# A streamed transformer layer: single-unit loads for the last 40 weight units, and attention keys projected with the weights held in the array

**Trace summary.** One profiled execution on the slowest core, in us unless ns is written; L12 is line 12 of the kernel. 1 busy time (PEld: TensorE's weight loads), 2 busy tenths in 40 slices (PEclk: granted clock), 3 DMA queues, 4 the chain that ended last, 5 costly groups with the idle time before them and its releaser, 6 DMA issues.

```text
span 908.9 us, 10762 instructions; the slowest of 8 cores (895.6 to 908.9 us)
## 1 busy us (share of the span) xinstructions
PE 737.5 (81%) x3869; PEld 287.5 (32%) x3869; DVE 186.6 (21%) x516; ACT 86.1 (9%) x207; POOL 6.6 (1%) x21
## 2 busy tenths in 40 slices
PE   4889989999999999869778777687777777665564
PEld 2333345644333334523222222222222222110122
DVE  0540133422221112021110322222222122000001
ACT  2010012311111000011000110000000000000000
POOL 1000000000000000000000000000000000000000
PEclk9988878888999999888899799989999889656667
DMA  8999999997899999999999999999999999998995
GB/s 279 340 343 349 344 328 336 340 343 222 260 335 344 344 336 345 343 345 342 329 345 344 340 346 345 344 340 340 343 342 343 344 337 349 339 343 309 337 344 205
DMA packets 22740, 300.48 MB, mean 331 GB/s; under 512 B 2758, under 2 KB 3210, under 8 KB 4370
## 3 DMA queue, kind: packets, MB, share of 16 engines
q1 hardware_dynamic: 21760, 298.87, 96.6%
q10 hardware_dynamic: 930, 0.93, 0.4%
HBM read 299.52 MB, written 0.26 MB: 330 GB/s over the span
## 4 chain that ended last, share of the span: by engine, by line
DMA 49%; PE 46%; DVE 2%; issue 1%; SPq 1%; ACT 1%; POOL 0%; POOLq 0%; DVEq 0%; ACTq 0%
DMA raw<-w 49%; PE ps_acc L986 27%; PE ps_fold L1051 4%; PE ps_x L997 3%; PE ps_x L1145 3%; PE ps_x L1115 2%; PE ps_x L1015 2%; PE ps_acc L980 2%; PE ps_x L1159 1%; DVE keys L806 0%; PE ps_x L1179 0%; PE ps_x L1170 0%; PE ps_x L1123 0%; DVE folded_in L726 0%; SPq L436 0%
## 5 line engine op out<-in xcount | busy, mean ns | idle before, releaser
L986 PE MATMUL ps_acc<-raw,op_x 128*34 128x512 f32 x1280 | 333.6, 659 | 78.2 <-DMA raw<-w 71.6
L986 PEld LDWEIGHTS ps_acc<-raw,op_x 128*34 128x34 f32 x1280 | 76.4, 119 | 268.8 <-issue 266.6
L726 DVE COPY folded_in<-ps_acc 34x512 f32<-34x512 f32 (+2 forms) x59 | 39.9, 676 | 361.9 <-PE ps_acc L986 260.4
L983 PE MATMUL ps_acc<-raw,g_op 128*32 128x512 f32 x264 | 54.1, 950 | 40.4 <-DMA raw<-w 40.4
L1051 PEld LDWEIGHTS ps_fold<-fold_two,folded_in 128*128 128x128 f32 x416 | 56.3, 210 | 52.0 <-issue 51.8
L528 ACT COPY folded_in<-ps_acc 34x512 f32<-34x512 f32 (+2 forms) x59 | 33.3, 565 | 403.8 <-PE ps_acc L986 302.6
L986 PE MATMUL ps_acc<-raw,op_b 128*34 128x512 f32 x256 | 62.1, 621 | 10.3 <-DMA raw<-w 8.9
L1051 PE MATMUL ps_fold<-fold_two,folded_in 128*128 128x34 f32 x416 | 62.1, 297 | 1.3 <-DVE folded_in L726 1.3
L986 PE MATMUL ps_acc<-raw,op_a 128*34 128x512 f32 x128 | 34.9, 697 | 10.0 <-DVE op_a L904 6.5
L980 PE MATMUL ps_acc<-raw,p_x 128*34 128x256 f32 x256 | 32.0, 403 | 4.2 <-DMA raw<-w 2.6
L983 PEld LDWEIGHTS ps_acc<-raw,g_op 128*32 128x32 f32 x264 | 9.8, 141 | 77.3 <-issue 77.1
(11 more groups left out here) (196 smaller groups left out, 376.9 us busy)
## 6 DMA issues: line engine op xcount, KB each, us to landing
raw<-w SPq DMA_DIRECT2D x138, 2048.0 KB, 27.4
raw<-w SPq DMA_DIRECT2D x3, 1024.0 KB, 8.8
xn<-x_feature SPq DMA_DIRECT2D x4, 640.0 KB, 14.0
x_tok<-x_token SPq DMA_DIRECT2D x1, 2048.0 KB, 35.0
raw<-w SPq DMA_DIRECT2D x2, 512.0 KB, 10.2
x_own<-x_own SPq DMA_DIRECT2D x1, 272.0 KB, 4.6
params<-params ACTq DMA_DIRECT2D x1, 265.0 KB, 4.8
w_gate<-w_gate ACTq DMA_DIRECT2D x1, 256.0 KB
```

The source lines that it names most:

```text
L726: nc.vector.tensor_copy(folded_in[64:64 + r, n % 2, 0:width], ps_acc[n % 2][64:64 + r, 0:width]).then_inc(evac_down, 1)
L983: last = nc.tensor.matmul(acc[OWN * kk:OWN * (kk + 1), :], g_op[:, k, :], w_k, start=(q_ == 0), stop=(q_ == per - 1))
L986: last = nc.tensor.matmul(acc[64 * half:64 * half + NQ, :], operand[name][:, k, :], w_k, start=(k < 2), stop=(k >= KT - 2))
```

**Starting point.**

| | before |
|---|---|
| time, two runs | 912.8 and 928.58 us |
| profiled execution: its time | 910.44 us |
| profiled execution: span of core 0, the slowest | 908.9 us |
| spans of cores 1 to 7 | 907.9, 898.1, 895.6, 904.2, 901.4, 896.1, 896.1 us |
| mean granted clock of cores 0 to 7 | 0.86, 0.85, 0.88, 0.88, 0.88, 0.89, 0.89, 0.90 |
| busy on core 0 | PE 737.5 us (81%), DVE 186.6 us, ACT 86.1 us |
| DMA | 300.48 MB, mean 331 GB/s |
| chain that ended last | DMA raw<-w 49%, PE 46% |

**Task.**

```python
def hybrid_layer(h, w_in, b_in, ...):
    xn = rmsnorm(h, g_pre_mix)
    z = xn @ w_in + b_in
    mq, mk, mv, mi, mf, mo, aq, ak, av, ga, gb = split_sections(z)
    hm = mlstm_chunkwise(mq, mk, mv, mi, log_sigmoid(mf))          # 8 heads, 128 keys, 256 values
    hm = hm * lax.rsqrt(jnp.mean(hm * hm, -1, keepdims=True) + EPS) * mh_norm
    ya = hm.reshape(B, L, 2048) * jax.nn.sigmoid(mo)
    yb = swa_sink_attention(aq, ak, av, sinks)                     # 32 heads, 4 key/value heads of 64
    y = (jax.nn.sigmoid(ga) * (ya @ w_a) + jax.nn.sigmoid(gb) * (yb @ w_b)) @ w_out
    h = h + rmsnorm(y, g_post_mix)
    return h + rmsnorm(conv_ffn(rmsnorm(h, g_pre_ffn), w_up, conv_w, conv_b, w_down), g_post_ffn)
```

**Modification.** Three things are changed. The last 40 units come as single transfers of 1 MB, from an array of their own in which each unit is contiguous, and unit `u` is issued only when unit `u - 5` (later `u - 4`, `u - 3`) has landed. The first two units come from that array as well. In the `akv` units the keys' weights are now the stationary operand (two blocks of 128 x 128) with 208 tokens passing, so that the keys come out with their features on the partitions; only the values keep tokens stationary, with 256 weight columns passing. The copies to `k_tok`, the four transposes and their waits are gone.

```diff
-SINGLE = {0: 0, 1: 1, N - 2: 2}
-FLIGHT = {pair: 3 if pair < N // 2 - 10 else 2 for pair in range(N // 2 - 20, N // 2)}
+SINGLE_FROM = N - 40
+FLIGHT = {u: 5 if u < N - 24 else 4 if u < N - 12 else 3 for u in range(SINGLE_FROM, N)}
...
-    return np.ascontiguousarray(stream.reshape(N // 2, 2, P, UNIT).transpose(0, 2, 1, 3))
+    singles = np.concatenate([stream[:2], stream[SINGLE_FROM:]])
+    pairs = stream[2:SINGLE_FROM].reshape(SINGLE_FROM // 2 - 1, 2, P, UNIT)
+    return singles, np.ascontiguousarray(pairs.transpose(0, 2, 1, 3))
...
             def load_single(u):
-                sp.dma_start(raw[:, u % RAW, :], w[u // 2][:, u % 2, :]).then_inc(single_full[SINGLE[u]], 16)
+                free(u)
+                if u in FLIGHT:
+                    sp.wait_ge(*full(u - FLIGHT[u]))
+                source = w_singles[u if u < 2 else u - SINGLE_FROM + 2]
+                if u < N - 1:
+                    sp.dma_start(raw[:, u % RAW, :], source).then_inc(single_full[u % RAW], 16)
+                else:
+                    for piece in range(2):
+                        part_of = slice(piece * UNIT // 2, (piece + 1) * UNIT // 2)
+                        sp.dma_start(raw[:, u % RAW, part_of], source[:, part_of]).then_inc(last_full[piece], 16)
...
-            for pair in range(PAIRS, N // 2 - 1):
+            for pair in range(PAIRS, SINGLE_FROM // 2):
                 load_pair(pair)
-            free(N // 2 - 1)
-            load_single(N - 2)
-            for piece in range(2):
-                part_of = slice(piece * UNIT // 2, (piece + 1) * UNIT // 2)
-                sp.dma_start(raw[:, (N - 1) % RAW, part_of], w[N // 2 - 1][:, 1, part_of]).then_inc(last_full[piece], 16)
+            for u in range(SINGLE_FROM, N):
+                load_single(u)
...
                 if u == KEYS_AT:
                     dve.wait_ge(akv_done, PER)
-                    for c, (k0, n) in enumerate(KEY_PARTS):
-                        nc.vector.tensor_copy(k_tok[0:n, c, :], X[2 + c][0:n, 0:A_KV * DH]).then_inc(kt_ready, 1)
-                        nc.vector.tensor_tensor(v_tok[0:n, c, :], X[2 + c][0:n, A_KV * DH:BLK], b_av[0:n, :], ALU.add).then_inc(v_ready, 1)
-                if u == KEYS_AT + 1:
-                    dve.wait_ge(k_turned, 1)
                     dve.wait_ge(k_zero, 1)
...
+                if u == KEYS_AT + 1:
+                    for c, (k0, n) in enumerate(KEY_PARTS):
+                        nc.vector.tensor_tensor(v_tok[0:n, c, :], X[3][0:n, c * A_KV * DH:(c + 1) * A_KV * DH], b_av[0:n, :],
+                                                ALU.add).then_inc(v_ready, 1)
...
                     w_k = raw[:, u % RAW, kk * BLK:(kk + 1) * BLK]
+                    for ct in range(2):
+                        nc.tensor.matmul(X[2][:, ct * NK:(ct + 1) * NK], w_k[:, ct * P:(ct + 1) * P], xn[:, k, KEY0:TX],
+                                         start=(k == 0 and ct == 0), stop=(k == KT - 1 and ct == 1))
                     for c, (k0, n) in enumerate(KEY_PARTS):
-                        last = nc.tensor.matmul(X[2 + c][0:n, :], xn[:, k, KEY0 + k0:KEY0 + k0 + n], w_k, start=(k == 0), stop=(k == KT - 1))
+                        last = nc.tensor.matmul(X[3][0:n, c * A_KV * DH:(c + 1) * A_KV * DH], xn[:, k, KEY0 + k0:KEY0 + k0 + n],
+                                                w_k[:, 2 * P:2 * P + A_KV * DH], start=(k == 0 and c == 0), stop=(k == KT - 1 and c == 1))
...
-                if u == KEYS_AT:
-                    pe.wait_ge(kt_ready, 2)
-                    pe.wait_ge(v_ready, 2)
-                    for ct in range(2):
-                        for c, (k0, n) in enumerate(KEY_PARTS):
-                            last = nc.tensor.transpose(X[2][:, ct * NK + k0:ct * NK + k0 + n], k_tok[0:n, c, ct * P:(ct + 1) * P], ident[0:n, 0:n])
-                    last.then_inc(k_turned, 1)
```

More of the change, by code:

```diff
@@ L106 @@
 RAW = 2 * PAIRS
-assert N % RAW == N % RAW // 2 * 2
-SINGLE = {0: 0, 1: 1, N - 2: 2}
-FLIGHT = {pair: 3 if pair < N // 2 - 10 else 2 for pair in range(N // 2 - 20, N // 2)}
+SINGLE_FROM = N - 40
+assert SINGLE_FROM % RAW == 0
+FLIGHT = {u: 5 if u < N - 24 else 4 if u < N - 12 else 3 for u in range(SINGLE_FROM, N)}
 HALF = BLK // 2
@@ L224, in given @@
         return nc.dram_tensor(name, list(shape), F32, kind="ExternalInput").ap()
-    w = given("w", N // 2, P, 2, UNIT)
+    w_pairs, w_singles = given("w_pairs", SINGLE_FROM // 2 - 1, P, 2, UNIT), given("w_singles", N - SINGLE_FROM + 2, P, UNIT)
     params_d = given("params", P, N_PARAMS)
@@ L305, in build_program @@
         b_av, att_mask, sink_rows = put("b_av", [P, A_KV * DH]), put("att_mask", [2 * NQ, NK]), put("sink_rows", [2 * NQ, 2 * ATT_STEPS])
-        att_p_at = base[0]
         att_p = put("att_p", [2 * NQ, 2, 2, NK])
-        k_tok = put("k_tok", [P, 2, A_KV * DH], F32, att_p_at)
         att_t, att_s = lay(sig_b_at, att_t=([P, 2, 2, 2 * NQ], F32), att_s=([2 * NQ, 2, 16], F32))
@@ L346, in build_program @@
         pair_full = [sem(f"pair_full{n}") for n in range(PAIRS)]
-        single_full = [sem(f"single_full{n}") for n in range(len(SINGLE))]
+        single_full = [sem(f"single_full{n}") for n in range(RAW)]
         unit_done, evac_up, evac_down, fold_done, fold_used = (sem(n) for n in ("unit_done", "evac_up", "evac_down", "fold_done", "fold_used"))
@@ L355, in build_program @@
         sel_ready, em_ready, expo_ready, decay_ready = (sem(n) for n in ("sel_ready", "em_ready", "expo_ready", "decay_ready"))
-        gates_copied, gates_folded, kt_ready, k_turned, scores_copied, scores_folded = (
-            sem(n) for n in ("gates_copied", "gates_folded", "kt_ready", "k_turned", "scores_copied", "scores_folded"))
+        gates_copied, gates_folded, scores_copied, scores_folded = (sem(n) for n in ("gates_copied", "gates_folded", "scores_copied", "scores_folded"))
         akv_done, k_zero, k_ready, v_ready, qw_done, qw_left, qw_right = (
@@ L401, in full @@
         def full(u):
-            if u in SINGLE:
-                return single_full[SINGLE[u]], 16
+            if u < 2:
+                return single_full[u], 16
+            if u >= SINGLE_FROM:
+                turn, slot = divmod(u - SINGLE_FROM, RAW)
+                return single_full[slot], 16 * (turn + 1 + (slot < 2))
             turn, slot = divmod(u // 2, PAIRS)
@@ L410, in _, with free @@
             sp.dma_start(x_own[:], x_own_d).then_inc(x_own_in, 16)
[L412 to L424, removed]
+            def free(u):
+                before = u - RAW
+                if before >= 0:
+                    name, b, q_, per = UNITS[before]
+                    if name == "akv":
+                        sp.wait_ge(akv_done, q_ + 1)
+                    elif name == "k":
+                        sp.wait_ge(qw_done, 2 * b + 2)
+                    else:
+                        sp.wait_ge(unit_done, PLAIN_NO[before])
             def load_pair(pair):
-                free(pair)
+                free(2 * pair)
+                free(2 * pair + 1)
                 slot = 2 * (pair % PAIRS)
-                sp.dma_start(raw[:, slot:slot + 2, :], w[pair]).then_inc(pair_full[pair % PAIRS], 16)
+                sp.dma_start(raw[:, slot:slot + 2, :], w_pairs[pair - 1]).then_inc(pair_full[pair % PAIRS], 16)
             def load_single(u):
-                sp.dma_start(raw[:, u % RAW, :], w[u // 2][:, u % 2, :]).then_inc(single_full[SINGLE[u]], 16)
+                free(u)
[4 more added lines that the diff above has]
+                    sp.dma_start(raw[:, u % RAW, :], source).then_inc(single_full[u % RAW], 16)
+                else:
+                    for piece in range(2):
+                        part_of = slice(piece * UNIT // 2, (piece + 1) * UNIT // 2)
+                        sp.dma_start(raw[:, u % RAW, part_of], source[:, part_of]).then_inc(last_full[piece], 16)
             load_single(0)
@@ L1221 @@
     conv_w, conv_b = np.asarray(conv_w)[0], np.asarray(conv_b)[0]
-    stream = weight_stream(w_in, np.asarray(w_a)[0], np.asarray(w_b)[0], np.asarray(w_out)[0], np.asarray(w_up)[0],
+    singles, pairs = weight_stream(w_in, np.asarray(w_a)[0], np.asarray(w_b)[0], np.asarray(w_out)[0], np.asarray(w_up)[0],
                            np.asarray(w_down)[0])
@@ L1248 @@
         maps.append({
-            "w": stream, "params": params, "w_gate": w_gate, "b_gate": b_gate, "b_av": b_av, "sink_rows": sink_rows,
+            "w_pairs": pairs, "w_singles": singles, "params": params, "w_gate": w_gate, "b_gate": b_gate, "b_av": b_av, "sink_rows": sink_rows,
             "x_feature": np.ascontiguousarray(every.T.reshape(KT, P, TX).transpose(1, 0, 2)),
```

**Predicted.** The weight stream sets the end, core 0 counting. About 6 us of PE time refills its DMA gap, so the kernel gains 4 to 5 us, the tail 0: from 910.4 to about 906 us; prediction 907 us, range 898 to 920.

**Outcome.** Change in run time: -0.75%.

The changed kernel takes 900.31 us (median of 43 runs, 894.59 to 903.72) where the kernel before takes 912.24 us (42 runs, 898.79 to 930.63). The ratio is 0.9925, with a 95% interval of 0.9905 to 0.9945: about 7 us faster. The ratio compares undisturbed runs alone, which is why it is closer to 1 than the two medians.

A forecast was written before the change was run, and what follows sets the result against it.

The forecast's parts named there:

- the early stretch: From 200 to 260 us on slow-clock cores 0 and 1: about 6 us of PE time refills the DMA gap; kernel gains 4 to 5 us.
- the tail: Last 40 units: transfers already follow one another at full rate, so 0, at best 1 to 2 us from the dip near 822 us.
- the stream of weights sets the end, and only low-clock cores lose part of it early: Whole kernel: DMA engines 97 to 100% busy at about 342 GB/s, except 266 GB/s from 200 to 260 us on core 0.
- The projection, 3.0 us less for 928 instead of 1024 columns: Attention projection, just ahead of the DMA gap: about 3.0 of 32 us go if doubled weight loads stay hidden behind matmuls.
- The transposes' 0.6 us: After the attention projection: the four transposes go, 0.65 us.
- the wait for the keys: PE behind the attention projection: most of its 2.82 us wait goes, since the keys can start at the projection's end.
- The rival of the forecast: Last 40 units: smaller transfers and tighter limit let engines run dry, 6 us, 917 us without head's gain; over 2% slower: 0.04.

The follow-up runs named there:

- The stream part alone: Kernel before with single units for the last 40, limits 5, 4, 3, and the first two units from their own array; keys as before: 907.46 us, ratio 0.9883.

**Why the prediction was right in kind and too small in size.**

**The forecast** was a small gain, from 910.4 us to 907 us (range 898 to 920), of which 4 to 5 us were to come from the early stretch and nothing from the tail. Measured were 900.3 us against 912.2 us, by the ratio of 0.9925 about 7 us less; the profiled executions fell by 11.8 us (908.9 to 897.1 us on the slowest core).

**The main cause on the slowest cores** is TensorE's shorter and unbroken early stretch, on cores that are at a low clock there. It frees the buffers sooner and so keeps the stream of weights fuller. When 200 of the 280 units were still to come, such cores stood at 280.1 to 283.2 us with the old keys (four cores, in two kernels) and at 274.5 to 275.5 us with the new (four cores, in two others): about 7 us. The second part, a fuller stream over the last 40 units, is seen in the profiles of this result but was not shown by itself. And the parts do not add up in the kernel's time. The new keys without the last 40 units gave ratios of 0.9969 (0.9918 to 1.0020) and 0.9974 (0.9947 to 1.0001), not clear of noise. The single units without the new keys gave 0.9883 (0.9828 to 0.9937) in four runs on one chip and 1.0017 (0.9977 to 1.0057) in twelve on another. The whole change gave 0.9925 and, on another chip, 0.9940 (0.9914 to 0.9966). The kernel's time is that of the slowest of eight cores, so a part that helps only some cores can leave it where it was. That may be why the keys alone gave so little, but no run tested it, and it does not explain why the single units alone left the median core at 894.25 us (893.55 us before).

**That the stream of weights sets the end, and only low-clock cores lose part of it early: right.** Before, a core whose granted clock was 0.80 from 120 to 200 us moved 266 GB/s from 200 to 260 us, a core at 1.00 moved 342. With everything of the change but the last 40 units, cores with a mean clock under 0.865 ended at 902.9 us instead of 907.3 us, and the median over all cores stayed (900.0 and 899.85 us). With the last 40 units changed and the keys left, the kernel gained nothing (ratio 1.0017, 0.9977 to 1.0057); its slowest cores were low-clock cores at 278 and 284 GB/s in that stretch.

**The projection, 3.0 us less for 928 instead of 1024 columns: right.** Its pieces on the chain are 31.6 us before and 28.8 us after, 2.8 us. The doubled weight loads stayed hidden. The transposes' 0.6 us are gone, and the wait for the keys shrank from 2.82 to 0.74 us, 2.1 us. Together 5.5 us; about 6 were forecast. Of the projection's 2.8 us the first of its four units had 0.7, and these bought nothing: TensorE stood in a wait of 3.35 us for VectorE behind it and went on at 62.6 us before and 62.7 us after. So 4.8 us counted.

**What was missed there: the clock behind the wait.** On the slowest core, a low-clock one both times, TensorE reached the matmuls of the mLSTM scores 8.8 us earlier, at 176.8 instead of 185.6 us. Of the 4 us beyond the 4.8, 2.3 us stand in the pieces right after the wait: 32 matmuls in 1.27 instead of 1.93 us, the next unit in 2.10 instead of 3.41, the first attention scores in 1.01 instead of 1.33. Before, the granted clock fell to 0.50, the 1.2 GHz level, after TensorE had stood still for 2.8 us, and stayed there about 6 us; after, it held 0.81. Putting a wait of 3.7 us back into the changed kernel, by idle VectorE work, brought the fall to 0.50 back on all eight cores. The Trainium skill tells of this in "TensorE: Matmul & The Clock Gate", section "HAM oscillation — how this bites in real kernels", where waits for data re-throttle the array; this case's rows agree, with a wait for VectorE as the cause. The other 1.6 us are luck of these two executions: behind the same wait of 3.35 us, which the change leaves as it is, the clock was at 0.50 to 69.5 us before and to 67.1 us after. In the kernel with the last 40 units as before and the new keys, two low-clock cores had no such luck (0.53 and 0.60 from 65 to 70 us) and still reached the score matmuls at 180.1 and 180.2 us, where the cores with old keys took 185.3 to 189.2 us. What the low clock behind the wait costs the kernel stays open: with a wait of 3.7 us put back the changed kernel still took only 0.9921 (0.9888 to 0.9954) of the time of the kernel before, and it was not run without the wait on that chip.

**"In the tail the transfers already follow one another at full rate; I count 0, at best 1 to 2 us": this is the step that failed.** It was read from the slowest core, whose last four-unit steps took 12.2 us, and taken as full but for one stretch from 200 to 260 us; but even on that core the DMA share from 820 to 870 us was 0.95, at 324 GB/s. On the other cores the same steps took up to 13.6 us, and the eight cores moved 308 to 336 GB/s, after the change 331 to 340. The time from the moment when 40 units were still to come to the end of a core was 134.2 to 141.3 us before (median 136.8 us) and 132.6 to 135.1 us after (133.6 us). Full-clock cores ended at 891.5 to 894.6 us instead of 895.6 to 904.2 us. On the slowest core the lead was 7.8 us with 200 units to come and 10.2 us with 40 to come, and the last landing came 14.3 us sooner; 2.5 us of that were given back because TensorE had more left to do behind the landing (11.2 us instead of 8.7). So the last 40 units brought that core 4.1 us less 2.5, or 1.6 us, of the 11.8. The 2.4 us between 200 and 40 units lie where nothing was changed, and their cause is not known.

**The rival of the forecast, that smaller transfers would let engines run dry, did not come true.** It was the pairs that ran dry: with two pairs allowed, the next is issued only when one has wholly landed and one is left. Three pairs to the end filled the queue (share 1.00, 343 GB/s), and on five cores of eight the last pairs landed together, so that the end came 13.7 to 14.8 us behind them. The kernel gained nothing clear by it (ratio 0.9971, 0.9930 to 1.0013). Single units had 8.6 to 12.7 us behind the last landing. Whether 6 and 4 units were allowed or 5, 4 and 3 made no difference (907.95 and 907.46 us).

**What stays open:** what the last 40 units are worth. The stream part alone gave 1.2% on one chip, in four runs in which hardly a core was late, while it gave nothing on another. In the profiled executions of the first chip the last 40 units took no less time to the end as single units (136.4 and 137.0 us) than as pairs (135.6 and 134.6 us). On a third chip they took 137.6 us as pairs and 135.9 us as single units. Whether a stream's shape has any part in how often a core is at a low clock early was not settled. Nor were contiguous and strided reads of the last 40 units told apart.

**What to carry to other kernels.**

Where a kernel streams weights, a wait of TensorE ahead of a PE-bound stretch can take more of TensorE's time than its length, because the clock falls behind it (here 2.8 us of waiting and 2.3 us behind it); look for it in the granted clock, by windows of 2 us, and expect the kernel to get back only what its slowest core gets. Near the end of the stream, read the rate on every core, not on the slowest: a limit on transfers in flight can starve the queue if it is coarse, and make the last landings bunch if it is loose. Judge such a limit by two numbers together, the last landing and the time from it to the end, and by more than one execution.

**What the runs showed that had not been expected.**

- After 2.8 us without a matmul the granted clock fell to 0.50 and stayed there for about 6 us; after a wait of 3.7 us it did so on eight cores of eight, for about 4 us. After 0.74 us (a core at 0.81) and after 1.26 us (a core at 1.00) it did not. How long it stays down is not set by the wait's length: behind one and the same wait of about 3.35 us near 61 us it was 3 us on one core and 6 to 7 us on others.
- Some cores, in pairs (0 and 1, or 6 and 7), hold a clock of 0.81 from about 75 us to somewhere between 210 and 235 us, while the others hold 1.00; in the changed kernel TensorE had no wait over 0.74 us in it up to 200 us, so it is no matter of idling; which pair it is changes from run to run.
- The same kernel before took 900.8, 910.6 and 914.7 us (medians) on three chips; the cores stream at 338 to 340 GB/s (400 to 760 us) on the slowest of them and at 342 to 345 on the fastest.
